# Every second 4 MB weight load of the expert loop goes to ScalarE's DMA queue

### Which function is being tuned?

```
gu = xb @ w_gate_up[e] + b_gate_up[e]
gate = jnp.minimum(gu[:, :D_FF], SWIGLU_LIMIT)
up = jnp.clip(gu[:, D_FF:], -SWIGLU_LIMIT, SWIGLU_LIMIT)
glu = gate * jax.nn.sigmoid(SWIGLU_ALPHA * gate)
return ((up + 1.0) * glu) @ w_down[e] + b_down[e]
```

### What does the change do?

In the coarse loop SP keeps the first half of each gate/up block and the first expert's down weights. The second halves and the second expert's down weights are issued by ScalarE, with the same waits on `gu_used` and `dn_used`, the same sizes, and the same semaphores when they have landed. The fine loop and `fetch_last` stay with SP alone. On ScalarE turns 1 and 2 are written out, turns 3 to 13 are a loop with the loads in it, and turn 14 is written out without loads.

```diff
-            def fetch(i, fine):
+            def fetch_half(i):
                 e = [expert(i * 2 + (b + 2)) for b in range(2)]
+                for b in range(2):
+                    sp.wait_ge(gu_used, i * (2 * NCHUNK) + (b * NCHUNK + 2))
+                    sp.dma_start(fill(GU[b], 0, 2), gu_dram(e[b], 0, 2)).then_inc(gu_loaded[b][0], 16)
+                sp.wait_ge(dn_used, i * (2 * DCHUNK) + DCHUNK)
+                sp.dma_start(DN[0], dn_whole(e[0])).then_inc(dn_loaded[0], 16)
...
             with sp.Fori(FINE, turns_fetch) as i:
-                fetch(i, False)
+                fetch_half(i)
...
+            def fetch_gate_up(i, b):
+                e = expert(i * 2 + (b + 2))
+                act.wait_ge(gu_used, i * (2 * NCHUNK) + (b + 1) * NCHUNK)
+                act.dma_start(fill(GU[b], 2, 2), gu_dram(e, 2, 2)).then_inc(gu_loaded[b][2], 16)
+
+            def fetch_down(i):
+                e = expert(i * 2 + 3)
+                act.wait_ge(dn_used, i * (2 * DCHUNK) + 2 * DCHUNK)
+                act.dma_start(DN[1], dn_whole(e)).then_inc(dn_loaded[1], 16)
+
-            def pair_of_experts(i):
+            def pair_of_experts(i, fetching=False):
+                if fetching:
+                    fetch_gate_up(i, 0)
                 sigmoid(0, i * 2)
                 turned_hidden(i * 2, hT)
+                if fetching:
+                    fetch_gate_up(i, 1)
                 sigmoid(1, i * 2 + 1)
                 rows_placed(i)
                 expert_rows(0, i * 2)
                 turned_hidden(i * 2 + 1, hT)
+                if fetching:
+                    fetch_down(i)
                 expert_rows(1, i * 2 + 1)
...
-            with act.Fori(1, turns_less) as i:
+            for i in range(1, FINE):
                 pair_of_experts(i)
+            with act.Fori(FINE, turns_fetch) as i:
+                pair_of_experts(i, True)
+            pair_of_experts(turns_fetch)
```

More of the change, by code:

```diff
@@ L484, in fetch_first, with fetch_fine @@
                     sp.dma_start(dn_fill(b, c), dn_dram(e[b], c)).then_inc(dn_loaded[b], 16)
-            def fetch(i, fine):
+            def fetch_fine(i):
                 e = [expert(i * 2 + (b + 2)) for b in range(2)]
-                m = 1 if fine else 2
                 for b in range(2):
-                    for c in range(0, NCHUNK, m):
-                        sp.wait_ge(gu_used, i * (2 * NCHUNK) + (b * NCHUNK + c + m))
-                        sp.dma_start(fill(GU[b], c, m), gu_dram(e[b], c, m)).then_inc(gu_loaded[b][c - c % 2], 16)
+                    for c in range(NCHUNK):
+                        sp.wait_ge(gu_used, i * (2 * NCHUNK) + (b * NCHUNK + c + 1))
+                        sp.dma_start(fill(GU[b], c), gu_dram(e[b], c)).then_inc(gu_loaded[b][c - c % 2], 16)
                 for b in range(2):
[L494 to L500, removed]
+                    for c in range(DCHUNK):
+                        sp.wait_ge(dn_used, i * (2 * DCHUNK) + (b * DCHUNK + c + 1))
+                        sp.dma_start(dn_fill(b, c), dn_dram(e[b], c)).then_inc(dn_loaded[b], 16)
+            def fetch_half(i):
+                e = [expert(i * 2 + (b + 2)) for b in range(2)]
+                for b in range(2):
[3 more added lines that the diff above has]
+                sp.dma_start(DN[0], dn_whole(e[0])).then_inc(dn_loaded[0], 16)
             def fetch_last(i):
@@ L518, in _ @@
             with sp.Fori(1, FINE) as i:
-                fetch(i, True)
+                fetch_fine(i)
             with sp.Fori(FINE, turns_fetch) as i:
-                fetch(i, False)
+                fetch_half(i)
             fetch_last(turns_fetch)
@@ L1170, in expert_rows, with expert @@
                 last.then_inc(y_ready, 1)
-            def pair_of_experts(i):
+            def expert(slot):
+                return act.value_load(slot_e[0:1, bass.ds(slot, 1)], min_val=0, max_val=EXPERTS - 1)
+            def fetch_gate_up(i, b):
[9 more added lines that the diff above has]
+                    fetch_gate_up(i, 0)
                 sigmoid(0, i * 2)
                 turned_hidden(i * 2, hT)
+                if fetching:
+                    fetch_gate_up(i, 1)
                 sigmoid(1, i * 2 + 1)
@@ L1198, in _ @@
             act.wait_ge(dve_steps, DVE.at("turns_less"))
+            turns_fetch = act.value_load(turns[0:1, 1:2], min_val=EXPERTS // 2 - 2, max_val=(EXPERTS + MAX_MORE) // 2 - 2)
             turns_less = act.value_load(turns[0:1, 0:1], min_val=EXPERTS // 2 - 1, max_val=(EXPERTS + MAX_MORE) // 2 - 1)
-            with act.Fori(1, turns_less) as i:
+            act.wait_ge(dve_steps, DVE.at("main_e"))
+            for i in range(1, FINE):
                 pair_of_experts(i)
+            with act.Fori(FINE, turns_fetch) as i:
+                pair_of_experts(i, True)
+            pair_of_experts(turns_fetch)
             last_pair(turns_less)
```

### What does the profiler show before the change?

The page is one execution under the profiler, slowest core; times in us unless marked ns, Lnnn a source line. Parts: engine busy times, 40 slices in busy tenths (PEclk is TensorE's granted clock), DMA queues, the critical chain, the costliest instruction groups (busy, mean ns, idle before and its releaser), DMA issues.

```text
span 1032.9 us, 11916 instructions
## 1 busy us (share of the span) xinstructions
PE 987.2 (96%) x4712; PEld 406.1 (39%) x4712; DVE 204.8 (20%) x442; ACT 134.8 (13%) x272; POOL 47.1 (5%) x137
## 2 busy tenths in 40 slices
PE   9999999999999999999989898998979898998998
PEld 5556453434343434343424242333424242333433
DVE  1147243020202021212112121102112120102112
ACT  1346211101010101010101010010101010010101
POOL 0342000000000000000000000000000000000000
PEclk9999999999999999999999999999999999999999
DMA  9974989999999999999999999999999999999997
GB/s 342 353 307 172 421 313 424 426 427 426 431 427 437 430 430 431 434 431 431 431 434 430 431 433 433 430 431 433 431 431 430 434 433 430 433 433 430 424 425 291
DMA packets 32056, 423.66 MB, mean 410 GB/s; under 512 B 4806, under 2 KB 5988, under 8 KB 15140
## 3 DMA queue, kind: packets, MB, share of 16 engines
q1 hardware_dynamic: 28880, 420.23, 96.1%
q10 hardware_dynamic: 3156, 3.16, 0.9%
HBM read 422.32 MB, written 2.63 MB: 411 GB/s over the span
## 4 chain that ended last, share of the span: by engine, by line
PE 85%; DMA 7%; SPq 4%; issue 2%; another core or an unknown queue 2%; ACT 0%; DVE 0%; ACTq 0%; DVEq 0%
PE bank L822 39%; PE bank L871 18%; PE bank L804 5%; PE bank L772 4%; DMA ring<-in_w_gate_up_dram 4%; SPq L512 4%; PE bank L585 3%; PE bank L812 3%; PE bank L568 3%; PE bank L732 3%; DMA dring<-in_w_down_dram 2%; PE bank L856 2%; PE bank L576 1%; PE bank L629 1%
## 5 line engine op out<-in xcount | busy, mean ns | idle before, releaser
L822 PE MATMUL bank<-ring,work 128*64 128x512 f32 x2048 | 455.3, 598 | 38.5 <-issue 20.7
L822 PEld LDWEIGHTS bank<-ring,work 128*64 128x64 f32 x2048 | 147.6, 138 | 328.9 <-issue 321.4
L871 PE MATMUL bank<-dring,work 128*64 128x512 f32 x960 | 212.6, 595 | 0.0
L1485 DVE TENSOR_SCALAR work<-bank 128x512 f32<-128x512 f32 x32 | 22.1, 692 | 567.0 <-PE bank L822 567.0
L871 PEld LDWEIGHTS bank<-dring,work 128*64 128x64 f32 x960 | 66.3, 137 | 124.3 <-issue 122.5
L1169 ACT ACTIVATE work<-bank 64x512 f32<-64x512 f32 x60 | 35.5, 591 | 240.4 <-PE bank L871 240.1
L1156 ACT ACTIVATE bank<-work 128x512 f32<-128x512 f32 x32 | 19.2, 601 | 353.6 <-DVE work L1485 353.6
L804 PE MATMUL bank<-work 128*128 128x512 f32 x128 | 59.2, 605 | 0.0
L772 PE MATMUL bank<-work,hn 128*128 128x128 f32 x480 | 56.1, 275 | 0.0
L772 PEld LDWEIGHTS bank<-work,hn 128*128 128x128 f32 x480 | 54.8, 192 | 0.0
L1367 DVE TENSOR_TENSOR work<-bank,ffn_gain_pk 128x512 f32<-128x512 f32 x30 | 20.8, 692 | 131.7 <-PE bank L772 131.7
(11 more groups left out here) (199 smaller groups left out, 410.1 us busy)
## 6 DMA issues: line engine op xcount, KB each, us to landing
ring<-in_w_gate_up_dram SPq DMA_DIRECT2D x44, 4096.0 KB, 50.7
dring<-in_w_down_dram SPq DMA_DIRECT2D x22, 4096.0 KB, 48.3
ring<-in_w_gate_up_dram SPq DMA_DIRECT2D x36, 2048.0 KB, 18.5
dring<-in_w_down_dram SPq DMA_DIRECT2D x14, 2048.0 KB, 16.6
ring<-in_w_gate_up_dram SPq DMA_DIRECT2D x8, 1024.0 KB, 6.7
dring<-in_w_down_dram SPq DMA_DIRECT2D x7, 1024.0 KB, 38.5
dring<-in_w_down_dram SPq DMA_DIRECT2D x10, 512.0 KB, 7.5
ring<-in_w_in_dram SPq DMA_DIRECT2D x2, 2048.0 KB, 26.3
```

What stands on the lines that cost most here:

```text
L822: last = nc.tensor.matmul(ps[64 * h:64 * h + 64, :], xeT[:, k, b * SLOT:(b + 1) * SLOT], half_columns(GU[b][:, k, u * FF:(u + 1) * FF], h) ...
L871: last = nc.tensor.matmul(down_of[b][64 * h:64 * h + 64, :], hT[:, o:o + SLOT], DN[b][:, c * 4 + k, h * HALF:(h + 1) * HALF], start=c == 0 ...
```

### How long did it take before?

| | us |
|---|---|
| median of 3 runs | 1034.87 (1034.66 to 1035.24) |
| span of the profiled execution, first to last instruction | 1032.9 |
| median less that span | 2.0 |
| TensorE busy | 987.2 (96% of the span) |
| VectorE, ScalarE, GpSimd busy | 204.8, 134.8, 47.1 |
| mean rate of all DMA | 410 GB/s |

### What happened to the run time?

New time over old: 1.0144, so slower.

The changed kernel takes 1050.20 us (median of 4 runs, 1048.42 to 1051.16), the kernel before 1034.92 beside it: ratio 1.0144, 95% interval 1.0130 to 1.0157. That is 15.3 us slower; 14.8 was forecast. The profiled execution took 1048.42 us with a span of 1046.6, so it is the shortest of the four; its span lies 13.7 us above the one of before.

A forecast was written before the change was run, and what follows sets the result against it. DMA was taken to bound the coarse loop, with any later TensorE start on the last pair paid almost in full at the end. 1034.9 + 13.2 (order) + 1.6 (clock) = 1049.7 us, own range 1042 to 1056.

The forecast's parts named there:

- What bounds: Coarse loop: DMA bounds, TensorE waits 5.8 us a turn; at the end, a later last-pair start shows almost in full.
- 1.5 us of reserve: Last pair, kernel before: only 1.5 us is waiting, TensorE's work without waits taking 49.1 us from its start.
- ScalarE's part at 0: Coarse loop: ScalarE's three issues and expert-number loads a turn are covered by existing waits and cost 0 us.
- The order, 13.2: End of kernel: pair 14's changed landing order starts the last pair at 989.4 instead of 974.69, ending 13.2 us later.
- Equal division: Coarse loop: DMA engines divide time equally between two busy queues, so a 4 MB transfer takes 19.42 us.
- not to run dry: Coarse loop: ScalarE's transfers start 9, 8 and 6 us after their buffers come free, so its queue always has work.
- The clock, 1.6: Turn 14: the 4.6 us wait before the second gate/up lowers TensorE's clock, costing 1.6 us, bounds 0 and 1.6.
- A smaller share for ScalarE: Coarse loop's end: SP's queue runs into pair 15 while DN1 of pair 14 lacks; 25.9 us late, 1060.8 us, chance 0.17.
- The rival on the other side, a higher rate: Coarse loop: no engine stands still between transfers, so the rate rises; at 3%, 445 GB/s, 1030.6 us, chance 0.05.
- both queues end together: Pair 14: DN0 and DN1 land together at 965.2, last pair starts at 983.4; 7.2 us plus clock, 1043.7 us, chance 0.08.
- The order of issue: Coarse loop: both queues' transfers run in the order they were issued, so nothing changes; 1034.9 us, chance 0.06.

The follow-up runs named there:

- the two runs with less work: Up half's matmuls of 12 of the last pair's 16 k-rows left out: in the kernel before 1034.89 us, in the changed kernel 1040.20 us.
- the first experiment: Changed kernel with two queues in coarse turns 3 to 10 only, SP issuing all six loads in turns 11 to 13: 1035.20 us, ratio 1.0001 to the kernel before.

### Why was the prediction right?

Step by step, the number predicted and the one of the profiled execution:

| | predicted | measured |
|---|---|---|
| rate with two queues | 432 GB/s | 432 |
| GU0a of pair 4 lands | 349.7 | 353.8 |
| waits in a coarse turn, GU0a and GU1a | 1.2, 4.6 | 1.13, 4.27 |
| TensorE starts on GU1 of turn 14 | 951.8 | 952.48 |
| DN1 of pair 14 lands | 957.8 | 960.8 |
| DN0 of pair 14 lands | 964.5 | 965.7 |
| last pair starts | 989.4 | 990.24 |
| its last matmul ends | 1038.5 | 1039.1 |

(Landings are issue and time to landing: 307.71 + 46.1, 934.82 + 26.0, 923.64 + 42.1.) The 14.8 us forecast and the 15.3 measured are closer than their parts: by the medians the order came out a little under its 13.2 (12.4 with the clock kept up) and the clock above its 1.6, and these two misses make up for each other in part. That much of the agreement is luck.

**What bounds.** DMA in the loop. At the end it is the landing of the last data before the change and TensorE's work after it: the two runs with less work show both sides. The 1.5 us of reserve are there: the last pair starts 15.55 us later in the changed kernel (990.24 and 974.69), its last down matmul ends 13.80 us later (1039.12 and 1025.32), so 1.75 us were taken up.

**ScalarE's part at 0.** Right: in the changed kernel a sigmoid starts 0.6 us after the issue ahead of it, and no wait of TensorE names it; the eight turns of the first experiment and the doubled issues of the one with all loads on ScalarE cost nothing.

**The order, 13.2.** Right, and it is the cause: it depends on the last three turns alone (15.5 us of loss with just these, none without them), and keeping TensorE's clock up leaves 12.4. Two pieces of its working were wrong. "Equal division" holds by packets, and at the entry to the coarse loop SP's queue still held loads of 2 MB with packets of half the size. So SP's rest took longer than double (from 321 to 326 us SP's queue moved 38 packets and 0.62 MB, ScalarE's 47 and 1.54 MB) and GU0a came at 353.8 instead of 349.7. It did little harm, because the second acted the other way: ScalarE's queue, which was said not to run dry, did so once. Its load of DN1 was issued at 353.27, and from 354 to 356 us the DMA view has 24 packets of 32 KB in SP's queue and no data in ScalarE's. SP's queue had the engines to itself, and GU1a landed at 370.8, 17.0 us after GU0a instead of 19.4, only 1.7 late. Another microsecond went in one turn of 57.05 us (from 487.49 to 544.54, after a slow piece of 10.03 us), and by turn 14 0.7 us were left of the four. With all loads on ScalarE, where large and small packets meet for a whole turn, the same mistake put the expectation some 20 us too high.

**The clock, 1.6.** Right in sign, low in size, and in other turns than I had it. In the profiled execution the piece before the last pair ran at the full clock (7.09 at 952.48) and the loss in turn 13 (9.76 instead of 7.09) was gone in the next wait, so this run, the shortest, is 13.7 us of span above before with no clock term at the end. In the profile with two queues in the last three turns the piece took 8.78 us at the same place (951.70). Over the runs it comes to 2 to 3 us by the medians, with intervals that overlap.

**The rivals.** A smaller share for ScalarE did not happen in the changed kernel (429 packets each), but it was made on purpose with the 2 MB loads on ScalarE: 18.4 us late, where the prediction's price for it was 25.9. The rival on the other side, a higher rate, falls by the GB/s: two queues moved no more than one. That both queues end together does not hold either: DN1 of pair 14 landed at 960.8 and DN0 at 965.7. The order of issue was not kept: ScalarE's loads landed 20 us sooner after their issue than SP's. What the Trainium skill ("DMA: Bandwidth & Descriptors", "Issuing engines are not separate DMA queues") says, that only issue time is saved, holds for the rate: 432 GB/s with one queue and with two. Of the order of landing it says nothing, and that order cost this kernel most of the 15.3 us.

### What carries over to other kernels?

Where one DMA queue is kept full and its order is the order of use, it is a schedule; here a second queue added no bandwidth and broke the schedule. Price such a change by what the consumer has still to do when the last data arrive: inside a long loop a change in order is given back, at its end it is paid. And when two queues do share the engines, count in packets: with packets of half the size a queue had a third of the bytes instead of half.

### What did the runs show of the hardware?

- Two queues with work at once share the engines by packets: 148 to 148 with 66% and 34% of the engines' time and of the bytes (32 and 16 KB packets), 429 to 429 with equal ones. 32 KB per partition in one piece went as one packet.
- The sum of the two was 432 GB/s with equal packets (706 to 764 us), 430 with one queue's loads in 2 MB parts (300 to 900 us of either run), and 428 in the 15 us of the run with all loads on ScalarE; one queue alone had 432 with 4 MB loads and 428 with 2 MB.
- In the changed kernel's profile a piece of 32 matmul records took 8.4 to 10.0 us after each of the seven waits of 4.0 to 4.3 us, and 7.09 after the shorter ones (0.9 to 2.9 us). In the kernel before, two of the eight waits of 2.6 us were followed by a piece of 8.6 to 8.7 us, the other six by 7.09. With 3.6 us of matmuls without use in the long wait, every such piece took 7.09 and the mean granted clock was 0.999.
